# RWKV recurrence on TensorE: the older unit's carry products between those of the newer unit's second z, and its first solution products ahead of the newer unit's first X and Y

## The chip, the cores and the metric

The kernel runs on one core of one Trainium2 chip. The metric is the device time of one execution in microseconds, here the median of three runs.

## The reference, cut to what matters

Two transformer blocks over 256 tokens of width 1024. The second block's first layer is an RWKV-7 time mix with 16 heads of 64; its recurrence is the part that the change touches:

```python
def wkv7(r, w, k, v, a, b):
    # S_t = S_{t-1} diag(w_t) + (S_{t-1} a_t) b_t^T + v_t k_t^T ;  y_t = S_t r_t
    def step(S, inp):
        r_t, w_t, k_t, v_t, a_t, b_t = inp
        sa = jnp.einsum('bhvk,bhk->bhv', S, a_t)
        S = S * w_t[:, :, None, :] + sa[..., None] * b_t[:, :, None, :] + v_t[..., None] * k_t[:, :, None, :]
        y = jnp.einsum('bhvk,bhk->bhv', S, r_t)
        return S, y
```

All else (feed-forwards, sparse and window attention, projections) is dense products and stands as it is.

## The kernel before

The recurrence is done in chunks: the 256 tokens are two stretches of 128, the 16 heads four groups of four, and a unit is one stretch of one group. So there are eight units, u = 0 to 7. For each unit a triangular system of 128 by 128 a head is solved; the kernel inverts its two 64 by 64 diagonal blocks by doubling and then solves in two halves.

The doubling has five levels n = 0 to 4. A level is: `pe_z(u, n)`, eight 64 by 64 products into the PSUM bank gp (line 2831); a copy of z to SBUF by ScalarE, `act_z` (line 3054); `pe_xy(u, n)`, products of z with the two inverses so far, X (line 2873) and Y (line 2877) into acc; and `dve_x` and `dve_y` on VectorE (lines 3172 and 3179), which put the new blocks of X and Y in their place. The next z waits for `dve_x`.

The solution of a unit follows its last level: `pe_rhs` (lines 2889 and 2892) builds the right side; `pe_u_first` (line 2902, four products) gives the upper half of u, copied by ScalarE in `act_u` (line 3063); `pe_carry` (line 2910, four products) multiplies it into the lower half's right side, added by VectorE in `dve_carry` (line 3187); `pe_u_second` (line 2918) gives the lower half, and `pe_y_first` and `pe_y` (lines 2929 to 2950) the output. Each of these is for the older unit u - 1 and stands in TensorE's stream between the levels of the newer unit u. The stream is written out by hand in the loop of `pe_core`, and each engine runs its own list in that order; semaphores tie them together. `pe_z_beside` (lines 2831 and 2845) already holds two kinds of products head by head: the newer unit's z 0 and the older one's last Y. `pe_columns` (line 2783) transposes the next unit's rows, and the two ScalarE copies of line 3035 take them.

A product of 64 by 64 uses one quarter of the array. With "row half" for the 64 partitions that are read and "column half" for those that are written: z and X use the two crossed quarters, Y the two straight ones, `pe_u_first` the quarter of the second row half and first column half, `pe_carry` that of the first row half and first column half. In the profile each product of f32 is two rows on PE, so eight products are x16 and four are x8.

Of the kernel before, what the change touches and what calls it, by code (L numbers as in the profile page):

```python
# [33 lines left out]
HD = 64  # L34
# [40 lines left out]
HALF = P // 2  # L75
# [101 lines left out]
def build(nc, a, out):  # L177
    with ExitStack() as ctx:
# [3 lines left out]
        def ps(name, shape):  # L182
            return ctx.enter_context(nc.psum_tensor(name, shape, F32))
# [26 lines left out]
        acc = ps("acc", [P, NT, D])  # L210
# [9 lines left out]
        def rows(slot):  # L220
            return arena[slot][:, :].rearrange("p (t d) -> p t d", t=NT)
# [1962 lines left out]
        class TimeMix:  # L2184
# [711 lines left out]
            def pe_u_first(self, T, u):  # L2896
# [5 lines left out]
                    mm = T.e.matmul(acc[0:HALF, s, m * HD:(m + 1) * HD], self.y_inv[s][HALF:P, m, :], self.rhs_buf[s][HALF:P, m, :], start=True, stop=True)  # L2902
                mm.then_inc(*T.one(self.u))

            def pe_carry(self, T, u):

                s = u % 2
                T.e.wait_ge(self.u_done, 2 * u + 1)
                for m in range(4):
                    mm = T.e.matmul(acc[0:HALF, s, 512 + m * HD:512 + (m + 1) * HD], self.mt[s][0:HALF, m, 0, 0:HALF], self.u_buf[s][0:HALF, m, :], start=True, stop=True)  # L2910
                mm.then_inc(*T.one(self.carry))

            def pe_u_second(self, T, u):

                s = u % 2
                T.e.wait_ge(self.carry_done, u + 1)
                for m in range(4):
                    mm = T.e.matmul(acc[HALF:P, s, m * HD:(m + 1) * HD], self.y_inv[s][0:HALF, m, :], self.rhs_buf[s][0:HALF, m, :], start=True, stop=True)
                mm.then_inc(*T.one(self.u))
# [49 lines left out]
            def pe_core(self, T):  # L2969
                self.pe_columns(T, 0)  # L2970
                self.pe_v_token(T, 1, range(0, 1))
                self.pe_pairs(T, 0, 0)
                self.pe_pairs(T, 0, 1)
                self.pe_v_token(T, 1, range(1, 2))
                self.pe_a_mat(T, 0)
                self.pe_v_token(T, 1, range(2, 3))
                self.pe_z(T, 0, 0)
                self.pe_v_token(T, 1, range(3, 4))
                self.pe_xy(T, 0, 0)
                self.pe_z(T, 0, 1)  # L2980
                self.pe_xy(T, 0, 1)
                self.pe_columns(T, 1)
                self.pe_z(T, 0, 2)
                self.pe_xy(T, 0, 2)
                for u in range(1, self.UNITS):
                    self.pe_z(T, u - 1, 3)
                    self.pe_pairs(T, u, 0)
                    self.pe_xy(T, u - 1, 3)
                    self.pe_pairs(T, u, 1)
                    self.pe_z(T, u - 1, 4)  # L2990
                    self.pe_a_mat(T, u)
                    self.pe_rhs(T, u - 1)
                    self.pe_z_beside(T, u)
                    if u + 1 < self.UNITS:
                        self.pe_columns(T, u + 1)
                    self.pe_xy(T, u, 0)
                    self.pe_u_first(T, u - 1)
                    self.pe_z(T, u, 1)
                    self.pe_carry(T, u - 1)
                    self.pe_xy(T, u, 1)  # L3000
                    self.pe_u_second(T, u - 1)
                    self.pe_z(T, u, 2)
                    self.pe_y_first(T, u - 1)
                    self.pe_xy(T, u, 2)
                    self.pe_y(T, u - 1)
                last = self.UNITS - 1
                y = rows(7)[:, 0, :]
                self.pe_z(T, last, 3)
                T.e.wait_ge(self.g2_loaded, 64)
                T.e.wait_ge(self.y_done, last)  # L3010
                self.pe_gate(T, 0, 0)
                self.pe_xy(T, last, 3)
                self.pe_gate(T, 0, 1)
                self.pe_z(T, last, 4)
                self.turn.pe_wide(T, 0, 0, self.spare_bank(0), y, (self.y_rows, 1))
                self.pe_xy(T, last, 4)
                self.turn.pe_wide(T, 0, 1, self.spare_bank(1), y, (self.y_rows, 2))
                self.pe_rhs(T, last)
                self.pe_out_part(T, 0, 0, range(0, 1))
                self.pe_u_first(T, last)  # L3020
                self.pe_out_part(T, 0, 0, range(1, 2))
                self.pe_carry(T, last)
                self.pe_out_part(T, 0, 0, range(2, 3))
                self.pe_u_second(T, last)
                self.pe_out_part(T, 0, 0, range(3, 4))
                self.pe_y_first(T, last)
                self.pe_y(T, last)
# [1024 lines left out]
```

## Time and profile before

| | |
|---|---|
| median of 3 runs | 1386.43 us (1385.94 to 1387.81) |
| profiled execution, its own time | 1387.97 us |
| its span | 1386.2 us |
| PE busy | 1358.7 us, 98% |
| DVE, ACT, POOL busy | 836.2, 700.0, 59.1 us |
| the recurrence | about 784 to 910 us from the span's start |

The span is the time from the first to the last instruction of the profiled execution; the time outside it is 1.8 us. PE is TensorE's matmul, PEld its weight load, DVE VectorE, ACT ScalarE, POOL GpSimd. A row's `[0.36 <-PE acc L2902]` says that the engine sat idle for 0.36 us before it and what released it.

### The profile page before, as it was taken

The page shows a single profiled execution, that of the slowest core. Times are in us where ns is not written, and L with a number is a line of the kernel's source. Part 1 is how long each engine was busy: PE and PEld are TensorE (multiplying, and loading weights), DVE is VectorE, ACT ScalarE, POOL GpSimd, SP SyncE. Part 2 cuts the span into 40 slices and gives each one's busy share as a digit, 9 for nine tenths or more (in the row PEclk, how much of TensorE's full clock was granted, in tenths as well). Part 3 has the DMA queues.
Part 4 walks back from the last instruction along what each step waited for, and adds up shares of the span by engine and source line. Part 5 has one row for each costly group of instructions (what it writes and reads, how often), then busy time and mean ns, then how long its engine had stood idle before and what let it go on. Part 6 is the DMA issues. An engine that isn't in the chain of part 4 may idle for free.

```text
span 1386.2 us, 23874 instructions
## 1 busy us (share of the span) xinstructions
PE 1358.7 (98%) x8959; PEld 1112.5 (80%) x8959; DVE 836.2 (60%) x1211; ACT 700.0 (50%) x1128; POOL 59.1 (4%) x59
## 2 busy tenths in 40 slices
PE   9999999999999999999999999899999999999999
PEld 7888877778888878888787687678888887888887
DVE  5455577875755465445784666565555677555554
ACT  5444456675465464444553554335444566644443
POOL 0000000000000000000001121210000010000000
DMA  8655546566454565555362101315555651265552
GB/s 290 220 182 182 182 145 199 166 189 200 160 166 153 148 205 193 195 189 197 119 197 76 62 4 34 113 46 169 182 192 183 224 176 52 85 213 187 183 190 107
DMA packets 145681, 220.26 MB, mean 159 GB/s; under 512 B 16776, under 2 KB 65310, under 8 KB 145472
## 3 DMA queue, kind: packets, MB, share of 16 engines
q1 hardware_dynamic: 145600, 219.14, 48.5%
q8 instruction: 56, 0.92, 0.3%
q14 instruction: 25, 0.20, 0.1%
HBM read 218.04 MB, written 1.05 MB: 158 GB/s over the span
## 4 chain that ended last, share of the span: by engine, by line
PE 90%; DVE 5%; ACT 3%; issue 1%; POOL 1%; DMA 0%; SPq 0%; POOLq 0%; ACTq 0%; DVEq 0%
PE acc L291 12%; PE acc L293 12%; PE acc L292 12%; PE gp L291 12%; PE gp L293 12%; PE gp L292 12%; PE gp L2831 1%; PE tp L969 1%; PE acc L2873 1%; DVE sb_w_lo L280 1%; ACT sb_arena L407 1%; ACT sb_xa_hi L460 1%; PE acc L1314 1%; ACT sb_w_hi L264 1%; PE tp L291 1%
## 5 line engine op out<-in xcount | busy, mean ns | idle before, releaser
L280 DVE TENSOR_TENSOR sb_w_lo<-sb_raw,sb_w_hi 128x1024 fp32r<-128x1024 f32 (+1 forms) x380 | 451.6, 1215 | 205.2 <-ACT sb_w_hi L264 203.5
L264 ACT ACTIVATE sb_w_hi<-sb_raw 128x1024 fp32r<-128x1024 f32 (+1 forms) x380 | 388.0, 1053 | 207.8 <-PE acc L293 106.8
L291 PE MATMUL gp<-sb_w_hi,sb_xa_hi 128*128 128x512 f32 (+1 forms) x752 | 298.4, 397 | 2.6 <-DVE sb_w_lo L280 1.0
L293 PE MATMUL gp<-sb_w_lo,sb_xa_hi 128*128 128x512 f32 (+1 forms) x752 | 291.6, 388 | 0.0
L292 PE MATMUL gp<-sb_w_hi,sb_xa_lo 128*128 128x512 f32 (+1 forms) x752 | 291.2, 387 | 0.0
L291 PEld LDWEIGHTS gp<-sb_w_hi,sb_xa_hi 128*128 128x128 f32 x752 | 141.3, 188 | 34.8 <-DVE sb_w_lo L280 3.7
L293 PEld LDWEIGHTS gp<-sb_w_lo,sb_xa_hi 128*128 128x128 f32 x752 | 141.2, 188 | 29.5
L292 PEld LDWEIGHTS gp<-sb_w_hi,sb_xa_lo 128*128 128x128 f32 x752 | 141.5, 188 | 27.1 <-issue 0.5
L291 PE MATMUL acc<-sb_w_hi,sb_mid_hi 128*128 128x512 f32 x400 | 156.2, 390 | 0.0
L293 PE MATMUL acc<-sb_w_lo,sb_mid_hi 128*128 128x512 f32 x400 | 155.8, 389 | 0.0
L292 PE MATMUL acc<-sb_w_hi,sb_mid_lo 128*128 128x512 f32 x400 | 155.6, 389 | 0.0
L820 DVE SCALAR_TENSOR_TENSOR sb_arena<-gp,sb_stat,sb_arena 128x256 f32<-128x256 f32 x44 | 19.6, 480 | 134.9 <-ACT sb_arena L797 134.9
L291 PE MATMUL acc<-sb_w_hi,sb_xa_hi 128*128 128x512 f32 (+1 forms) x240 | 94.9, 395 | 1.6 <-DVE sb_xa_lo L492 1.6
L797 ACT ACTIVATE sb_arena<-gp,sb_stat 128x256 f32<-128x256 f32 x44 | 18.9, 471 | 148.4 <-PE gp L293 148.4
L293 PE MATMUL acc<-sb_w_lo,sb_xa_hi 128*128 128x512 f32 (+1 forms) x240 | 91.9, 383 | 0.0
L292 PE MATMUL acc<-sb_w_hi,sb_xa_lo 128*128 128x512 f32 (+1 forms) x240 | 91.7, 382 | 0.0
L293 PEld LDWEIGHTS acc<-sb_w_lo,sb_mid_hi 128*128 128x128 f32 x400 | 75.1, 188 | 15.7
L292 PEld LDWEIGHTS acc<-sb_w_hi,sb_mid_lo 128*128 128x128 f32 x400 | 75.1, 188 | 15.4
L291 PEld LDWEIGHTS acc<-sb_w_hi,sb_mid_hi 128*128 128x128 f32 x400 | 75.1, 188 | 15.4
L420 POOL TENSOR_TENSOR sb_stat<-sb_stat,sb_half 128x1 f32<-128x1 f32 x26 | 16.0, 617 | 928.5 <-DVE sb_stat L411 928.5
L291 PEld LDWEIGHTS acc<-sb_w_hi,sb_xa_hi 128*128 128x128 f32 x240 | 45.1, 188 | 12.1 <-issue 3.4
L293 PEld LDWEIGHTS acc<-sb_w_lo,sb_xa_hi 128*128 128x128 f32 x240 | 45.1, 188 | 9.1
(427 smaller groups left out, 1791.1 us busy)
## 6 DMA issues: line engine op xcount, KB each, us to landing
sb_raw<-in_ffn_w SPq DMA_DIRECT2D x264, 256.0 KB, 4.3
sb_raw<-in_mlp_w SPq DMA_DIRECT2D x256, 256.0 KB, 2.9
sb_raw<-in_w_in SPq DMA_DIRECT2D x72, 256.0 KB, 3.2
sb_raw<-in_a_w_rkv SPq DMA_DIRECT2D x48, 256.0 KB, 4.0
sb_raw<-in_xattn_w_kv SPq DMA_DIRECT2D x32, 256.0 KB, 3.7
sb_raw<-in_w_out SPq DMA_DIRECT2D x16, 256.0 KB, 3.2
sb_raw<-in_xattn_w_q SPq DMA_DIRECT2D x16, 256.0 KB, 3.0
sb_raw<-in_xattn_w_o SPq DMA_DIRECT2D x16, 256.0 KB, 3.0
```

Source lines behind the costliest of these rows:

```text
L264: A.e.activation(w_hi[:, s, :, 0:n], raw[:, r, :, 0:n], ACT.Copy).then_inc(hi_done, 1)
L280: V.e.tensor_tensor(w_lo[:, s, :, 0:n], raw[:, r, :, 0:n], w_hi[:, s, :, 0:n].bitcast(F32), ALU.subtract).then_inc(lo_done, 1)
L291: e.matmul(dst, xh, wh, start=start, stop=False)
L292: e.matmul(dst, xl, wh, start=False, stop=False)
L293: return e.matmul(dst, xh, wl, start=False, stop=stop)
L407: A.e.activation(junk, src(t), ACT.Square, accum_out=self.st[:, t:t + 1]).then_inc(*A.one(self.squared))
L420: G.e.tensor_tensor(self.st[:, t:t + 1], self.st[:, t:t + 1], half[:, 0:1], ALU.pow).then_inc(*G.one(self.ready))
L460: A.e.activation(x[0][:, k, t * P:(t + 1) * P], tp[:, k // 4, (k % 4) * P:(k % 4 + 1) * P], ACT.Copy, scale=gains[:, gain + k:gain + k + 1 ...
L797: A.e.activation(self.silu[:, t, 0:256], gp[:, t, 0:256], ACT.Silu, scale=self.norm.st[:, t:t + 1]).then_inc(self.acted, 1)
L820: V.e.scalar_tensor_tensor(self.mid_rows[:, t, 0:256], gp[:, t, 256:512], self.norm.st[:, t:t + 1], self.silu[:, t, 0:256], ALU.mult, ALU. ...
L969: mm = T.e.transpose(tp[:, b, (2 * j + t) * P:(2 * j + t + 1) * P], self.mid_rows[:, t, at:at + P], ident)
L1314: mm = T.e.matmul(self.side(n)[:, j * self.KEYS[t]:(j + 1) * self.KEYS[t]], q, kk, start=True, stop=True)
```

## The change

`pe_u_first(u - 1)` goes from behind `pe_xy(u, 0)` to ahead of it. `pe_z(u, 1)` and `pe_carry(u - 1)` become one function that issues, head by head, the two z products and then the one carry product, behind the waits of both. Both edits are for u = 1 to 7; the solution of unit 7, behind the loop, is as before. No product is added or taken away.

```diff
+            def pe_carry_head(self, T, u, m):
+
+                s = u % 2
+                return T.e.matmul(acc[0:HALF, s, 512 + m * HD:512 + (m + 1) * HD], self.mt[s][0:HALF, m, 0, 0:HALF], self.u_buf[s][0:HALF, m, :], start=True, stop=True)
+
             def pe_carry(self, T, u):
 
-                s = u % 2
                 T.e.wait_ge(self.u_done, 2 * u + 1)
                 for m in range(4):
-                    mm = T.e.matmul(acc[0:HALF, s, 512 + m * HD:512 + (m + 1) * HD], self.mt[s][0:HALF, m, 0, 0:HALF], self.u_buf[s][0:HALF, m, :], start=True, stop=True)
+                    mm = self.pe_carry_head(T, u, m)
                 mm.then_inc(*T.one(self.carry))
+
+            def pe_z_carry(self, T, u):
+
+                self.pe_z_waits(T, u, 1)
+                T.e.wait_ge(self.u_done, 2 * (u - 1) + 1)
+                for m in range(4):
+                    z = self.pe_z_head(T, u, m)
+                    carry = self.pe_carry_head(T, u - 1, m)
+                    if m == 3:
+                        z.then_inc(*T.one(self.z[u % 2]))
+                        carry.then_inc(*T.one(self.carry))
...
                     if u + 1 < self.UNITS:
                         self.pe_columns(T, u + 1)
+                    self.pe_u_first(T, u - 1)
                     self.pe_xy(T, u, 0)
-                    self.pe_u_first(T, u - 1)
-                    self.pe_z(T, u, 1)
-                    self.pe_carry(T, u - 1)
+                    self.pe_z_carry(T, u)
                     self.pe_xy(T, u, 1)
```

On TensorE, in an odd unit of the loop, the stretch from the columns to z 1 is this before (2783 columns, 2873 and 2877 X and Y of level 0, 2902 `pe_u_first`, 2831 z):

```order
L2783 MATMUL tp<-sb_consts,sb_arena 128x128 x4
L2873 MATMUL acc<-sb_shadow 64x64 [waits rwkv_z_done1,rwkv_first_y]
...
L2877 MATMUL acc<-sb_shadow 64x64 x2
L2902 MATMUL acc<-sb_gain_b,sb_arena 64x64 [waits rwkv_rhs_done,rwkv_inv_y_done0]
L2902 MATMUL acc<-sb_gain_b,sb_arena 64x64 x3
L2831 MATMUL gp<-sb_shadow,sb_shade 64x64 [waits rwkv_x_done1]
```

And this of the changed kernel:

```order
L2783 MATMUL tp<-sb_consts,sb_arena 128x128 x4
L2902 MATMUL acc<-sb_gain_b,sb_arena 64x64 [waits rwkv_rhs_done,rwkv_inv_y_done0]
L2902 MATMUL acc<-sb_gain_b,sb_arena 64x64 x3
L2873 MATMUL acc<-sb_shadow 64x64 [waits rwkv_z_done1,rwkv_first_y]
...
L2877 MATMUL acc<-sb_shadow 64x64 x2
L2831 MATMUL gp<-sb_shadow,sb_shade 64x64 [waits rwkv_u_done,rwkv_x_done1]
```

The four products of `pe_u_first` now stand ahead of X and Y, with nothing of the older unit between X and Y and z 1, and z 1 waits for a second semaphore.

On TensorE, z 1 and the carry up to X and Y of level 1 in the same unit before:

```order
L2831 MATMUL gp<-sb_shadow,sb_shade 64x64 [waits rwkv_x_done1]
L2831 MATMUL gp<-sb_shadow,sb_shade 64x64 x7
L2910 MATMUL acc<-sb_gain_b,sb_arena 64x64 [waits rwkv_u_done]
L2910 MATMUL acc<-sb_gain_b,sb_arena 64x64 x3
L2873 MATMUL acc<-sb_shadow 64x64 [waits rwkv_z_done1,rwkv_inv_y_done1]
```

And of the changed kernel, where the carry's products are on line 2908 (the second and third pairs read as the first):

```order
L2831 MATMUL gp<-sb_shadow,sb_shade 64x64 [waits rwkv_u_done,rwkv_x_done1]
L2831 MATMUL gp<-sb_shadow,sb_shade 64x64
L2908 MATMUL acc<-sb_gain_b,sb_arena 64x64
...
L2831 MATMUL gp<-sb_shadow,sb_shade 64x64 x2
L2908 MATMUL acc<-sb_gain_b,sb_arena 64x64
L2873 MATMUL acc<-sb_shadow 64x64 [waits rwkv_z_done1,rwkv_inv_y_done1]
```

The carry has no stretch of its own any more; X and Y of level 1 follow the last pair at once in the stream. The lists of ScalarE, VectorE, GpSimd and the DMA queues keep their order.

## Rows read from the trace of the kernel before

**Rows 1.** The page, its first part: busy us, share, instructions.

```profile
span 1386.2 us, 23874 instructions
PE 1358.7 (98%) x8959; PEld 1112.5 (80%) x8959; DVE 836.2 (60%) x1211; ACT 700.0 (50%) x1128; POOL 59.1 (4%) x59
```

**Rows 2.** Windows, a unit's period: us, engines' busy time, PEclk, DMA share, GB/s.

```profile
811.00:824.00 13.00, 12.61 (x352) 10.74 (x350) 9.52 (x20) 7.11 (x18) 2.52 (x2) 1.00 0.01 3
```

**Rows 3.** Timeline of PE, unit 3, 825.9 to 827.7: start, duration, instruction.

```profile
825.98 0.60 PE L2783 MATMUL tp<-sb_consts,sb_arena 128*128 128x128 f32 x4
826.51 0.27 PE L2873 MATMUL acc<-sb_shadow 64*64 64x64 f32 x2
...
826.98 0.22 PE L2877 MATMUL acc<-sb_shadow 64*64 64x64 f32 x2
827.02 0.63 PE L2902 MATMUL acc<-sb_gain_b,sb_arena 64*64 64x64 f32 x8
```

**Rows 4.** Timeline of PE, unit 3, 827.7 to 829.5.

```profile
827.74 0.56 PE L2831 MATMUL gp<-sb_shadow,sb_shade 64*64 64x64 f32 x12
...
828.14 0.28 PE L2831 MATMUL gp<-sb_shadow,sb_shade 64*64 64x64 f32 x4
828.22 0.57 PE L2910 MATMUL acc<-sb_gain_b,sb_arena 64*64 64x64 f32 x7
828.89 0.27 PE L2873 MATMUL acc<-sb_shadow 64*64 64x64 f32 x2
```

**Rows 5.** Timeline of DVE, unit 3: last Y of unit 2, X 0, carry, X 1.

```profile
825.74 0.31 DVE L3179 COPY_PREDICATED sb_arena<-sb_levels,acc 128x128 f32<-128x128 uint8 x1
827.23 0.45 DVE L3172 COPY_PREDICATED sb_shadow<-sb_levels,acc 128x128 f32<-128x128 uint8 x1 [1.19 <-PE acc L2873]
...
828.83 0.41 DVE L3187 TENSOR_TENSOR sb_gain_b<-sb_gain_b,acc 64x256 f32<-64x256 f32 x1 [0.85 <-PE acc L2910]
829.61 0.29 DVE L3172 COPY_PREDICATED sb_shadow<-sb_levels,acc 128x128 f32<-128x128 uint8 x1 [0.37 <-PE acc L2873]
```

**Rows 6.** Timeline of ACT, unit 3: second columns copy, u, z 1.

```profile
826.71 0.62 ACT L3035 ACTIVATE sb_arena<-tp 128x512 f32<-128x512 f32 x1
827.68 0.38 ACT L3063 ACTIVATE sb_gain_b<-acc 64x256 f32<-64x256 f32 x1 [0.36 <-PE acc L2902]
828.47 0.28 ACT L3054 ACTIVATE sb_shadow<-gp 128x128 f32<-128x128 f32 x1 [0.41 <-PE gp L2831]
```

**Rows 7.** Timeline of PE, unit 3's z 0 beside the last Y, first and last of eight steps.

```profile
824.86 0.27 PE L2831 MATMUL gp<-sb_shadow,sb_shade 64*64 64x64 f32 x2
824.87 0.27 PE L2845 MATMUL acc<-sb_arena,sb_gain_b 64*64 64x64 f32 x2
...
825.29 0.25 PE L2831 MATMUL gp<-sb_shadow,sb_shade 64*64 64x64 f32 x2
```

**Rows 8.** Timeline of ACT, DVE and PE, unit 7 (no columns): levels 0 and 1.

```profile
882.92 0.29 ACT L3054 ACTIVATE sb_shadow<-gp 128x128 f32<-128x128 f32 x1 [0.23 <-PE gp L2831]
882.98 0.30 DVE L3179 COPY_PREDICATED sb_arena<-sb_levels,acc 128x128 f32<-128x128 uint8 x1 [0.22 <-PE acc L2845]
883.35 0.27 PE L2873 MATMUL acc<-sb_shadow 64*64 64x64 f32 x2 [0.47 <-ACT sb_shadow L3054]
885.29 0.28 ACT L3054 ACTIVATE sb_shadow<-gp 128x128 f32<-128x128 f32 x1 [0.42 <-PE gp L2831]
885.72 0.27 PE L2873 MATMUL acc<-sb_shadow 64*64 64x64 f32 x2
```

**Rows 9.** Chain that ended last, its two longest "issue" pieces here; windows ahead of each.

```profile
851.56 1.60 issue
888.89 0.89 issue
849.00:850.00 1.00, 1.00 (x34) 0.67 (x32) 0.42 (x3) 0.57 (x1) 0.00 (x0) 1.00 1.03 373
887.00:888.00 1.00, 1.00 (x30) 0.93 (x28) 1.00 (x1) 0.56 (x2) 0.00 (x0) 1.00 0.99 356
```

## The prediction, made before the changed kernel ran

> **What bounds the kernel now.** I read the page first: PE is busy 1358.7 of 1386.2 us [rows 1], and the kernel is TensorE's almost everywhere. The recurrence needs a closer look. A unit's period there is about 13 us, PE counts as busy for 12.61 of them, and the granted clock is 1.00 (the 2.4 GHz level) [rows 2]. That looks like an engine at its limit, but a row of a 64 by 64 product lasts 0.22 to 0.27 us and starts 0.06 us behind the one ahead of it, so its drain covers short waits. What bounds must be read from starts, so I went to the timelines of unit 3.
>
> The loop of one level is a ring over three engines. X and Y 0 start at 826.51 [rows 3]; VectorE takes X from 827.23 to 827.68 [rows 5]; z 1 starts at 827.74 [rows 4]; ScalarE copies it from 828.47 to 828.75 [rows 6]; X and Y 1 start at 828.89 [rows 4]. Everything of the older unit stands in the pauses of this ring. Two pauses matter.
>
> The pause between X and Y 0 and z 1: from 826.98 TensorE has only `pe_u_first`, whose eight rows run from 827.02 to 827.65 [rows 3], that is, the last starts 0.63 - 0.22 = 0.41 later, at 827.43. z 1 waits until 827.74 for VectorE. `pe_u_first` is free there, with 0.3 us to spare.
>
> The pause between z 1 and X and Y 1: the carry's last row starts at 828.22 + 0.57 - 0.22 = 828.57 and the next row would be possible 0.06 later, at 828.63, but X and Y 1 start at 828.89, 0.14 behind the end of ScalarE's copy. So the carry is free as well, with 0.26 us to spare. The chain of waits names such carry rows as the step ahead of X and Y 1; unit 7 shows that it is the copy. There X and Y 0 start at 883.35 with nothing ahead of them in the stream, 0.14 behind the end of the copy of z 0 (882.92 + 0.29 = 883.21), and X and Y 1, with the carry ahead, again 0.15 behind a copy (885.29 + 0.28 = 885.57, start 885.72) [rows 8].
>
> The one place of this stretch without a pause is the front of X and Y 0. Their z was copied long before, the columns' rows run from 825.98 for 0.60 us and X and Y 0 follow at 826.51 [rows 3]; the last of the columns' eight rows starts some 0.2 us earlier. TensorE's own stream sets that start.
>
> **The change part by part.** `pe_u_first` goes from a pause to the place without one. Its eight rows are 0.41 us from first to last start, so eight steps of 0.059 us are 0.47 us. Its wait, the older unit's last Y, ends at 825.74 + 0.31 = 826.05 [rows 5], before the columns have run out, so it does not wait itself in units 1 to 6. X and Y 0 start 0.47 us later, and VectorE's X, z 1, its copy and all behind it with them, since each waits for the one before. The bounds are 0.41 us (first to last start alone) and 0.51 us (X and Y 0's eight steps with the entry of the next group, 826.51 to 827.02). I take 0.48.
>
> In unit 7 there are no columns. The last Y is in place at 883.28 [rows 8]; two semaphores are waited for, so `pe_u_first` starts some 0.14 us later, at 883.42, and X and Y 0 at 883.89 instead of 883.35: 0.54 us.
>
> `pe_carry` leaves its own stretch. This removes eight steps from a pause that is set by the copy, so it is worth nothing: the cover was z 1's copy, and it is still there. What the new mixture costs z 1 is bounded by the same kind of mixture, z 0 beside the last Y: its eight steps go from 824.86 to 825.29, 0.061 us each, with four quarters in use [rows 7]. z alone takes 0.058 a step, from 827.74 (twelve rows and four, the last start at 828.14 + 0.28 - 0.22 = 828.20, that is 0.46 over eight steps). Nothing to 0.03 us; I take nothing.
>
> The Trainium skill ("TensorE: Matmul & The Clock Gate", The mechanism) speaks against the mixture: a weight load overlaps products in flight only where the row group is another one. The carry and the z product next behind it both read the first row half, so by that rule each carry product would stand alone and z 1's group would grow by eight steps, about 7 x 0.47 = 3.3 us more in all. The trace's mixture of z 0 and the last Y also puts products of one row half behind each other and keeps 0.061 us a step, so the sum follows the trace.
>
> A second semaphore ahead of z 1: z 1 waited for VectorE's X alone and started 0.06 us behind its end. X and Y, which wait for two, start 0.14 us behind theirs. The added wait costs 0.08 us if it is the number of semaphores that makes the difference, nothing if it is the engine that is waited for (ScalarE there, VectorE here). The second semaphore itself is early: with `pe_u_first` ahead of X and Y 0, ScalarE can copy u as soon as it has ended the columns at 827.33 [rows 6], from about 827.36 to 827.74, and z 1 would start at 827.74 + 0.48 = 828.22. If that cover of 0.5 us were gone, z 1 would wait for u, and the unit with it. I take 0.08.
>
> What comes earlier gains nothing. VectorE's carry waited 0.85 us for PE and ended 0.37 us before X 1 [rows 5]; it now ends earlier relative to X 1, and X 1 waits for PE as before. `pe_u_second` and `pe_y` had their inputs in time. GpSimd's masks and the weight chunks that are split in the units start from the same ring and shift with it.
>
> Sum: 7 x 0.48 = 3.4 with 0.06 more in unit 7, and 7 x 0.08 = 0.6: 4.0 us. Against it stands one place where time may be taken back. TensorE stops in mid-group for 1.60 us at 851.56 and for 0.89 us at 888.89, where no semaphore is waited for, and ahead of each stop the DMA engines are full (share 1.03 and 0.99) [rows 9]. I read these as instructions that came late behind bursts of loads. The first stop lies in unit 5 ahead of that unit's edit and its burst starts from the recurrence's own progress, so both shift together. The second burst starts before unit 7's edit and ends by itself; if the stop ends when the burst lets it, unit 7's 0.54 us vanish in it. I take 0.3 of it. The Trainium skill ("Runtime: NRT & Kernel Launch", Instruction fetch mechanics) says that instructions are streamed in blocks of 256 over a DMA queue of the sequencer's own and that this is mostly hidden; by that nothing would be taken back and the sum would be 4.0.
>
> So 3.6 to 3.7 us more. Against the profiled execution that is a span of 1386.2 + 3.6 = 1389.8 and a time of 1387.97 + 3.6 = 1391.6. This execution lies 1.54 above the median of the runs shown, so the forecast for the median is 1386.43 + 3.6 = 1390.0.
>
> **The rivals.**
>
> - *TensorE's stream is the limit* (faster). If the unit's 13 us were so many steps of PE, as a busy time of 12.61 suggests [rows 2], the place of `pe_u_first` would not matter, and the carry's eight own steps would be gone: 7 x 0.47 = 3.3 us less, 1383.1. It decides from the point where the 0.26 us ahead of X and Y 1 are PE's and not a wait. Against it stand the 0.14 us behind the copy, alike with and without a carry ahead.
> - *The bursts are met otherwise* (no change by measure). If TensorE, later in both places, finds its instructions there, the two stops of 2.49 us go, and 4.0 - 2.5 = 1.5 us are left: 1387.9. For it: they are the largest stops that no semaphore explains. Against: ahead of the first, nothing moves relative to its burst.
> - *Half of the insertion is covered* (no change by measure). If the 0.2 us between the columns' last start and X and Y 0 are a change of the array's shape that the small products of `pe_u_first` take over, and the second wait is free, a unit loses 0.28: 7 x 0.28 = 2.0, 1388.4. Against: `pe_u_first` needs the same entry behind the columns.
> - *The mixture is slow* (slower still). If the carry's products do add eight steps to z 1, 3.6 + 3.3 = 6.9: 1393.3. The steps of rows 7 speak against it.
>
> **How the numbers follow.** 0.2% of this kernel is 2.8 us, about what a measurement of it can tell from no change. Forecast 0.60, of which 0.08 lies below 2.8 us (insertion 0.41, no second wait); PE as the limit 0.10; bursts met otherwise 0.12; half covered 0.13; slow mixture 0.05. Slower: 0.52 + 0.05 = 0.57. Within: 0.08 + 0.12 + 0.13 = 0.33. Faster: 0.10. The forecast's own range is 1389.3 (7 x 0.41) to 1390.8 (7 x 0.54 + 0.6). The whole range leaves out PE as the limit and the slow mixture, 0.15 in all, and takes in both cases of no change with some tenths for the runs' scatter: 1387.2 to 1391.1.
>
> **What would show it.** In the changed kernel's unit 3, the columns' last rows should be followed by the eight rows of line 2902 and X and Y 0 about 0.48 us later relative to the columns; from X and Y 0 to z 1 PE should stand idle with no row in between, and z 1 start about 0.14 behind VectorE's X. z 1 with the carry should take eight steps of about 0.06, its copy start 0.73 behind z 1's start as before, and X and Y 1 start 0.14 behind the copy. From the columns' start to X and Y 1's start a unit should grow by about 0.56 us, seven times, and the stop at 888.89 shrink. The forecast is wrong if X and Y 0 start as early as before, if X and Y 1 start closer behind z 1, or if the stops near 851 and 888 change by a microsecond.

## The result, and the profile after

| | before | changed |
|---|---|---|
| median of 11 runs | 1386.35 us (1385.94 to 1389.27) | 1390.27 us (1388.73 to 1392.52) |
| ratio, 95% interval | | 1.0024 [1.0015, 1.0034] |
| profiled execution, its own time | 1387.97 us | 1388.81 us |
| its span | 1386.2 us | 1387.0 us |

The change costs 3.9 us by the medians and 3.3 by the ratio, 2.1 to 4.7 by its interval. The two profiled executions differ by 0.8 us only; why is told below.

The page of the changed kernel, first part:

```profile
span 1387.0 us, 23881 instructions
PE 1355.7 (98%) x8959; PEld 1109.6 (80%) x8959; DVE 836.7 (60%) x1211; ACT 699.6 (50%) x1128; POOL 59.1 (4%) x59
```

The same products, and PE counts as busy for 3.0 us less in a kernel that takes longer [rows 1]: the pauses grew. A window of 13 us in the recurrence shows it, 11.78 of them busy where it was 12.61 [rows 2]:

```profile
811.00:824.00 13.00, 11.78 (x327) 9.89 (x324) 9.51 (x20) 6.58 (x16) 2.51 (x2) 1.00 0.01 3
```

PE in unit 3 of the changed kernel, from the last columns to X and Y 1 (rows of X and Y between left out):

```profile
826.63 0.60 PE L2783 MATMUL tp<-sb_consts,sb_arena 128*128 128x128 f32 x4
827.16 0.62 PE L2902 MATMUL acc<-sb_gain_b,sb_arena 64*64 64x64 f32 x7
827.56 0.27 PE L2873 MATMUL acc<-sb_shadow 64*64 64x64 f32 x1
827.62 0.22 PE L2902 MATMUL acc<-sb_gain_b,sb_arena 64*64 64x64 f32 x1
...
828.85 0.27 PE L2831 MATMUL gp<-sb_shadow,sb_shade 64*64 64x64 f32 x2 [0.55 <-DVE sb_shadow L3186]
828.86 0.27 PE L2908 MATMUL acc<-sb_gain_b,sb_arena 64*64 64x64 f32 x1
...
829.31 0.22 PE L2831 MATMUL gp<-sb_shadow,sb_shade 64*64 64x64 f32 x2
829.32 0.22 PE L2908 MATMUL acc<-sb_gain_b,sb_arena 64*64 64x64 f32 x1
830.00 0.27 PE L2873 MATMUL acc<-sb_shadow 64*64 64x64 f32 x2 [0.46 <-ACT sb_shadow L3068]
```

DVE and ACT beside it: X 0, the carry, X 1; the copies of u and of z 1:

```profile
828.35 0.44 DVE L3186 COPY_PREDICATED sb_shadow<-sb_levels,acc 128x128 f32<-128x128 uint8 x1 [1.66 <-PE acc L2873]
...
829.62 0.41 DVE L3201 TENSOR_TENSOR sb_gain_b<-sb_gain_b,acc 64x256 f32<-64x256 f32 x1 [0.54 <-PE acc L2908]
830.72 0.29 DVE L3186 COPY_PREDICATED sb_shadow<-sb_levels,acc 128x128 f32<-128x128 uint8 x1 [0.69 <-PE acc L2873]
```

```profile
827.87 0.38 ACT L3077 ACTIVATE sb_gain_b<-acc 64x256 f32<-64x256 f32 x1
829.58 0.28 ACT L3068 ACTIVATE sb_shadow<-gp 128x128 f32<-128x128 f32 x1 [1.33 <-PE gp L2831]
```

From the start of the columns' last four rows to X and Y 0 it was 825.98 to 826.51, 0.53 us [rows 3]; now it is 826.63 to 827.56, 0.93. X 0 started 0.72 us behind the first row of X and Y [rows 3, 5] and now starts 0.79 behind it, since that first row slips ahead of the last row of `pe_u_first` (827.56 and 827.62) and the others don't. That is 0.47 us together. From X 0's end to z 1 it is 0.06 as before, from z 1 to X and Y 1 1.15 as before (827.74 to 828.89 [rows 4], 828.85 to 830.00). The price is all at the front; two pauses of 0.55 and 0.46 us now stand empty where the older unit's products were.

All seven units grow by 0.45 to 0.47 us from their columns or, in unit 7, from the pause ahead of it, to X and Y 1: 3.2 us. In the profiled pair most of this is hidden. The execution of before had the stop at 851.56 [rows 9]: from X and Y 0 of unit 4 to those of unit 5 it took 15.16 us, where e5 below, with the same stream up to there and no stop, took 13.29, so the stop cost it 1.87. The changed one also began the recurrence 0.28 us earlier (first X at 786.84, before 787.12), and some 0.3 us went in the stop near 889. So 3.24 - 1.87 - 0.28 - 0.29 = 0.8. The longest "issue" piece of the chain in the recurrence is now

```profile
889.88 0.71 issue
```

and there is none near 851. None of the eleven other profiles of this study has the stop near 851 either, those with the order of before among them; the profiled execution of before, 1.54 us above the first median, is the only one that had it. So its absence is not the change's doing.

### The profile page after: what moved, and what is told of

The parts are those of the page before. It is cut to its first block, busy times and chain, and to the rows that moved or that the text cites. A ratio compares the mean times of both kernels' runs of the same rounds, so it can differ in the third digit from the quotient of the medians.

```text
span 1387.0 us, 23881 instructions
## 1 busy us (share of the span) xinstructions
PE 1355.7 (98%) x8959; PEld 1109.6 (80%) x8959; DVE 836.7 (60%) x1211; ACT 699.6 (50%) x1128; POOL 59.1 (4%) x59
## 4 chain that ended last, share of the span: by engine, by line
PE 90%; DVE 5%; ACT 3%; issue 1%; POOL 1%; DMA 0%; SPq 0%; POOLq 0%; ACTq 0%; DVEq 0%
PE acc L291 12%; PE gp L291 12%; PE acc L293 12%; PE acc L292 12%; PE gp L293 12%; PE gp L292 12%; PE gp L2831 1%; PE tp L969 1%; PE acc L2873 1%; DVE sb_w_lo L280 1%; PE acc L1314 1%; PE tp L291 1%; ACT sb_arena L407 1%; ACT sb_xa_hi L460 1%; PE tp L293 1%
```

## The experiments

Times in each table row are medians of 5 to 11 runs, the ratio is against the kernel before on the same chip. A difference "by the ratio" below is the ratio less one, times the median of before (1386.5 to 1386.7).

| run | median us | ratio, 95% interval |
|---|---|---|
| e1, first products ahead alone | 1389.34 | 1.0022 [1.0013, 1.0031] |
| e2, mixture alone | 1392.26 | 1.0033 [1.0020, 1.0046] |
| e3, first products twice | 1392.43 | 1.0049 [1.0037, 1.0062] |
| e4, carry twice | 1388.88 | 1.0011 [1.0002, 1.0020] |
| e5, before with late gn loads | 1392.66 | 1.0042 [1.0029, 1.0055] |
| e6, changed with late gn loads | 1398.14 | 1.0073 [1.0060, 1.0085] |
| e7, other order of waits | 1385.44 | 0.9992 [0.9984, 1.0001] |
| e8, columns split | 1387.17 | 1.0003 [0.9994, 1.0011] |
| e9, changed with other order | 1388.59 | 1.0017 [1.0008, 1.0027] |
| e10, order and split | 1385.35 | 0.9992 [0.9983, 1.0001] |
| e11, e7 again | 1385.30 | 0.9992 [0.9982, 1.0001] |

**e1, the first products ahead alone.**

```diff
+                    self.pe_u_first(T, u - 1)
                     self.pe_xy(T, u, 0)
-                    self.pe_u_first(T, u - 1)
                     self.pe_z(T, u, 1)
```

> The kernel before with pe_u_first alone moved ahead of X and Y 0; z 1 and the carry stay apart. Ring theory (the pauses hide the older unit's products, the front of X and Y 0 hides nothing): all of the change's loss is here, 7 x 0.45 to 0.48 = 3.2 to 3.4 us more than before; in unit 3 columns to X and Y 1 takes 3.86 us, as in the changed kernel, against 3.41 before. Rival (TensorE's stream of steps is the limit): the place does not matter, as before within 0.5 us. Rival (the mixture is what costs): as before.

PE in its unit 3:

```profile
828.59 0.60 PE L2783 MATMUL tp<-sb_consts,sb_arena 128*128 128x128 f32 x4
829.12 0.62 PE L2902 MATMUL acc<-sb_gain_b,sb_arena 64*64 64x64 f32 x7
829.52 0.27 PE L2873 MATMUL acc<-sb_shadow 64*64 64x64 f32 x1
...
831.96 0.27 PE L2873 MATMUL acc<-sb_shadow 64*64 64x64 f32 x2 [0.18 <-ACT sb_shadow L3054]
```

0.93 us at the front and 831.96 for X and Y 1, 2.44 behind X and Y 0, exactly as in the changed kernel (827.56 to 830.00). The whole loss is this edit's, 3.1 us by the ratio; the mixture is worth nothing either way. TensorE's stream as the limit is ruled out.

All times of this profile lie some 2 us later than in the changed kernel's for a reason that the edit can't have made: TensorE's granted clock fell long before the recurrence. The same window in e1 and in before:

```profile
245.00:250.00 5.00, 5.00 (x20) 4.17 (x19) 4.65 (x14) 1.69 (x3) 0.00 (x0) 0.66 0.55 204
```

```profile
245.00:250.00 5.00, 5.00 (x28) 4.22 (x28) 4.65 (x14) 2.75 (x5) 0.00 (x0) 1.00 0.55 198
```

0.66 is a mixture of the 2.4 and 1.2 GHz levels. The profiles of e2 and e8 have the same fall. In these three the first X of the recurrence starts at 788.81 to 788.93, in the ten others at 786.77 to 787.35, so this fall cost some 1.8 us.

**e2, the mixture alone.**

```diff
-                    self.pe_u_first(T, u - 1)
                     self.pe_xy(T, u, 0)
+                    self.pe_u_first(T, u - 1)
                     self.pe_z_carry(T, u)
```

> The changed kernel with pe_u_first back behind X and Y 0; the carry is still issued between the products of z 1, so z 1 waits for ScalarE's copy of u. Ring theory: z 1 starts 0.05 us behind the end of that copy (828.06 in the trace before) instead of at 827.74, so 0.37 us a unit, 2.6 us more than before; from z 1 to X and Y 1 it stays 1.15 us. Rival (TensorE's stream is the limit): eight steps fewer a unit, 3.3 us less than before. Rival (the mixture is slow): z 1 to X and Y 1 grows by up to 0.47 us, 5.9 us more than before.

The copy of u (ACT) and the start of z 1 and of X and Y 1 (PE) in its unit 3:

```profile
830.41 0.38 ACT L3077 ACTIVATE sb_gain_b<-acc 64x256 f32<-64x256 f32 x1 [0.36 <-PE acc L2902]
```

```profile
830.94 0.27 PE L2831 MATMUL gp<-sb_shadow,sb_shade 64*64 64x64 f32 x2 [0.56 <-ACT sb_gain_b L3077]
...
832.11 0.27 PE L2873 MATMUL acc<-sb_shadow 64*64 64x64 f32 x2 [0.42 <-ACT sb_shadow L3068]
```

z 1 waits for u, and starts 0.15 us behind the copy's end, not 0.05: 0.47 us a unit instead of 0.37. The mixed group itself is as fast as z alone. The measured loss, 4.6 us by the ratio, is more than 7 x 0.47 = 3.3. Its profile shows what else there was. The early fall of the clock makes 1.8 us (first X at 788.93 instead of 787.12). A second fall, to 0.83 from 880 to 890 where before it was 1.00, goes with 1.5 more: X and Y 0 of unit 7 come 16.54 us behind those of unit 6, not 14.57 + 0.47. Units 3 and 4 take 0.5 more in their later levels, unexplained. The stop near 889 gives 0.9 back: from X and Y 2 to X and Y 3 of unit 7 it is 4.31 us instead of 5.17. Together, 3.3 + 1.8 + 1.5 + 0.5 - 0.9 = 6.2 us above the profiled execution of before without its stop (1387.97 - 1.87 = 1386.1) gives 1392.3, and this execution took 1392.26. The other four runs have no profile; the two shortest, 1390.04 and 1390.09, are the two with a mean granted clock of 1.000.

**e3, the first products twice.** `for m in list(range(4)) * (2 if u < self.UNITS - 1 else 1)` in `pe_u_first` of the changed kernel.

> The changed kernel with the four products of pe_u_first issued twice in units 1 to 7 (the same result is written again). Ring theory: eight more steps at the place without a pause, 7 x 0.47 = 3.3 us more than the changed kernel, so about 7.2 us more than before, and VectorE's wait ahead of X 0 grows by 0.47 each. Rival (half of the insertion is covered by what stands ahead of X and Y 0): the second helping costs more than the first did, the first 0.28 and the second 0.47 a unit.

In its unit 3 the columns' last rows start at 828.01, X and Y 0 at 829.41: 1.40 us, 0.47 more than with one helping. First and second cost the same, so nothing of the first is covered. The loss follows the dose: 6.8 us by the ratio and 5.7 by the medians, where 14 x 0.47 are 6.6. The two differ because two of the six runs, at a mean granted clock of 0.995, took 1396.3 and 1396.4 us, and the four others, at 1.000, 1391.9 to 1392.5.

**e4, the carry twice.** The same loop in `pe_carry` of the kernel before.

> The kernel before with the carry's four products issued twice in units 1 to 7, behind z 1 and ahead of X and Y 1. Ring theory: the first eight steps are free and 0.26 us are left in that pause, so the second eight steps cost 0.47 - 0.26 = 0.21 us a unit, 1.5 us more than before. Rival (the carry's steps are on the path, as the chain of waits shows them): 0.47 a unit, 3.3 us more. Nothing lost at all would say that the pause is longer than its starts show.

```profile
828.16 0.56 PE L2831 MATMUL gp<-sb_shadow,sb_shade 64*64 64x64 f32 x12
...
828.65 0.86 PE L2910 MATMUL acc<-sb_gain_b,sb_arena 64*64 64x64 f32 x12
829.31 0.27 PE L2873 MATMUL acc<-sb_shadow 64*64 64x64 f32 x2
829.32 0.27 PE L2877 MATMUL acc<-sb_shadow 64*64 64x64 f32 x1
829.35 0.22 PE L2910 MATMUL acc<-sb_gain_b,sb_arena 64*64 64x64 f32 x1
829.40 0.22 PE L2873 MATMUL acc<-sb_shadow 64*64 64x64 f32 x1
829.41 0.22 PE L2910 MATMUL acc<-sb_gain_b,sb_arena 64*64 64x64 f32 x1
...
830.19 0.62 PE L2918 MATMUL acc<-sb_gain_b,sb_arena 64*64 64x64 f32 x7
830.59 0.27 PE L2831 MATMUL gp<-sb_shadow,sb_shade 64*64 64x64 f32 x1
```

```profile
829.72 0.41 DVE L3187 TENSOR_TENSOR sb_gain_b<-sb_gain_b,acc 64x256 f32<-64x256 f32 x1 [1.33 <-PE acc L2910]
830.10 0.29 DVE L3172 COPY_PREDICATED sb_shadow<-sb_levels,acc 128x128 f32<-128x128 uint8 x1
```

X and Y 1 start 1.15 us behind z 1 (828.16 to 829.31), as before, though the carry has not run out: its last three rows start between those of X and Y, which begin in other quarters of the array. So not even twice the carry delays the first rows of X and Y 1, and the chain of waits, which names it, is misleading there. The time is lost by another way. VectorE's carry starts 1.56 us behind z 1 instead of 1.09, and it stands ahead of X 1 in VectorE's list: X 1 starts at 830.10, 0.79 behind X and Y 1 instead of 0.72. `pe_u_second`, which waits for VectorE's carry, starts at 830.19, 0.06 behind its end, and z 2 stands behind it in the stream. X and Y 2 so come 2.57 us behind X and Y 1 instead of 2.29. Later pauses take part of it back: from the first X of unit 0 to X and Y 1 of unit 7 it is 97.61 us, where before has 98.59 with the 1.87 of its stop, so 0.9 us more and not the 1.5 expected. The measured 1.5 by the ratio holds more than that: six of the eleven runs had a mean granted clock under 1.000 and a median of 1389.1, the five at 1.000 one of 1387.35, and in the profile, one of the six, the clock is 0.89 from 880 to 890. That the number fits the expected 1.5 is luck.

**e5 and e6, the gn loads one unit later.** `sp.wait_ge(self.y_done, self.GROUPS + 1)` instead of `self.GROUPS`, in the kernel before and in the changed one.

> The kernel before with the two gn loads (1 MB) started one unit later, when y of unit 4 is done. Theory (the 1.60 us stop at 851.56 is instructions that came late behind this burst, in some executions): no stop near 851; if other stops do not take its place, the median is that of before or up to 1.6 us lower. Rival (the stop has another cause): it stands where it stood, time as before.

> The changed kernel with the same later gn loads. If the stops of late instructions are what lifts the changed kernel's times above the 3.2 us that its seven units show, the median falls by up to 1.6 us against the changed kernel and the loss against before is near 3.2. If they are not, it stays at 3.9 us above before.

Both expectations failed: the loads were now late themselves. The chain of e5 holds

```profile
859.99 4.99 DMA sb_arena<-in_a_gn_b
```

and the window of this wait and the next one show TensorE's clock:

```profile
860.00:870.00 10.00, 4.94 (x92) 3.94 (x92) 3.88 (x8) 1.58 (x4) 0.00 (x0) 0.79 0.31 107
870.00:880.00 10.00, 9.83 (x260) 8.86 (x258) 5.49 (x13) 4.34 (x12) 4.19 (x3) 0.87 0.01 3
```

VectorE waited for this load until 864.98, and TensorE, which waited for VectorE, stood still from 862.24 to 867.68. The granted clock is 0.79 in the window of this stop and 0.87 in the next. As a test of the stop near 851 the pair says nothing, since the stop is absent from all profiles but that of before anyway.

**e7 and e11, the other order of the waits.**

```diff
+                T.e.wait_ge(self.z_done[s], LEVELS * i + n + 1)
                 if n == 0:
                     T.e.wait_ge(self.first_y, 2 * (u + 1))
                 else:
                     T.e.wait_ge(self.inv_y_done[s], LEVELS * i + n)
-                T.e.wait_ge(self.z_done[s], LEVELS * i + n + 1)
```

> The kernel before with the two waits ahead of every X and Y group in the other order: first z's copy, then the last Y (or first Y). Theory (of two waits, the one that is written last costs 0.14 us from its engine's end to TensorE's start when it is the late one, 0.06 when it is written first): X and Y 1 start 0.06 us behind the copy of z 1 instead of 0.14, as do the levels that the copy gates, 8 units with 1 to 4 such levels, 0.7 to 2.5 us less than before. Rival (the 0.14 us belong to two waits in any order, or to ScalarE as the releaser): as before.

> The kernel of e7 once more, to narrow its interval: 0.8 to 1.0 us under before if the effect is real, no difference if the first five rounds were chance. In its trace X and Y 1 again start 0.05 to 0.06 us behind the copy.

The copy of z 1 and X and Y 1 in e7's unit 3:

```profile
827.97 0.28 ACT L3054 ACTIVATE sb_shadow<-gp 128x128 f32<-128x128 f32 x1 [0.40 <-PE gp L2831]
```

```profile
828.30 0.27 PE L2873 MATMUL acc<-sb_shadow 64*64 64x64 f32 x2
```

0.05 us behind the copy instead of 0.14 [rows 4, 6]. Of two waits ahead of a product, the one written last costs 0.09 us more when it is the late one. 22 runs in two sets lie 1.0 and 1.2 us under before in the median (1386.47 and 1386.46 there) and their fastest, 1385.02 and 1384.77, 0.9 under the fastest of before (1385.94 and 1385.66). The traces agree: from the first X of unit 0 to X and Y 1 of unit 7 it is 95.80 and 95.81 us, and in before 98.59, of which 1.87 are the stop's, so 0.9 less. Each interval just reaches 1.0001, so by the times the gain is likely, not certain.

**e8 and e10, the columns split.** Of the eight transposes four stay ahead of X and Y 0, two go behind `pe_u_first`, two behind the carry, and ScalarE's second columns copy behind that of z 1; e10 has e7's order as well.

> The kernel before with the other use of the same pauses: of the next unit's eight transposes four stay ahead of X and Y 0, two go behind pe_u_first and two behind the carry (ScalarE's second copy of them goes behind that of z 1). Ring theory: the front of X and Y 0 loses four transposes, 0.45 us, until z's copy gates it (0.5 us earlier at most), and the pauses of 0.3 and 0.26 us take two each: up to 0.4 us a unit for six units, 1 to 2.4 us less than before. Rival (every change between the whole array and its quarters costs a drain): the gain is used up, as before or slower.

> The kernel before with both: the other order of the waits and the columns split. The split alone won 0.11 us a unit (X and Y 0 0.43 earlier, but 0.21 and 0.12 given back in the two pauses that now overflow), the order 0.09. If they add, 0.15 to 0.2 us a unit, 1 to 1.5 us under before; X and Y 0 starts 0.05 behind z 0's copy. Rival: in the pause of the carry the transposes now set the start of X and Y 1, the order wins nothing there, and the sum is that of the order alone, 0.8 us.

```profile
827.58 0.27 PE L2878 MATMUL acc<-sb_shadow 64*64 64x64 f32 x2
```

```profile
828.09 0.63 PE L2907 MATMUL acc<-sb_gain_b,sb_arena 64*64 64x64 f32 x8
828.65 0.44 PE L2787 MATMUL tp<-sb_consts,sb_arena 128*128 128x128 f32 x2
829.02 0.51 PE L2836 MATMUL gp<-sb_shadow,sb_shade 64*64 64x64 f32 x10
```

The first row is X and Y 0. They start 0.59 us behind the columns' start (826.99) instead of 1.03, which shows the front from the other side: what leaves it is won. z 1 then comes 1.44 instead of 1.23 us later and X and Y 1 1.27 instead of 1.15, as each pause overflows. A unit is 0.11 us shorter. Six such units are 0.6 us, less than the runs' scatter (interval 0.9994 to 1.0011), and the time does not show them. In e10 these three distances are the same as in e8, so in the pause that the transposes fill the order wins nothing, as its rival said.

**e9, the changed kernel with the other order.**

> The changed kernel with the other order of the two waits ahead of X and Y. If the order is worth the same wherever the copy gates, X and Y 1 start 0.05 us behind the copy of z 1 (1.06 behind z 1 instead of 1.15) and the kernel is about 0.8 us under the changed one, so 2.4 to 3.1 us above before: the loss at the front of X and Y 0 is not touched by it. Rival (the second wait of the mixed group is part of the loss and the orders interact): more than 1.5 us back.

X and Y 1 start 1.06 us behind z 1, and the median is 1.7 us under the changed kernel's; the ratios differ by 0.0007, 1.0 us, with intervals that overlap. The loss against before stays, 2.4 us.

## Why the prediction was right, and where a term was off

- **The ring and its pauses: right.** e1 has the whole loss, e3 its dose, e8 the reverse in its trace.
- **The insertion, 0.48 us a unit: right.** 0.47 measured, in e1, e3 and the changed kernel. In unit 7 I had 0.54 and it was 0.45: `pe_u_first` started at 883.96, 0.05 behind the last Y's end (883.91), not 0.14.
- **The carry and the mixture at nothing: right.** z 1's first and last steps start 0.46 us apart with the carry (828.85 to 829.31) as without (827.74 to 828.20), and e1 without the mixture equals the changed kernel. (My 0.058 us a step for z alone divided this 0.46 by eight; between eight steps there are seven distances, 0.066 in both kernels.) The reason that I gave was half right: I took X and Y 1 to be held by the copy with 0.26 us of room for the carry. e4 shows that the room does not end there.
- **The second wait, 0.08 us a unit, 0.6 in all: wrong.** It cost nothing. I had read 0.14 against 0.06 us as the number of semaphores; it is which of them is written last. In `pe_z_carry` the late one, X, is written first. e2, where the late one is u and is written last, has the 0.15, and e7 takes the 0.09 away.
- **0.3 us taken back in the second stop: about right.** The shift was 1.09 us at X and Y 1 of unit 7 (885.72 to 886.81) and 0.80 behind the stop (889.78 to 890.58). From X and Y 2 to X and Y 3 of unit 7 it was 5.17 us before, 4.93 in the changed kernel and 4.63 in e1, so 0.2 to 0.5, one execution each. That the stops are instructions that came late is not shown.
- **The first stop stays: wrong for the profile.** It went from 1.60 us to nothing, which is one of the signs that I had named for the forecast being wrong, and the sign of the rival "the bursts are met otherwise". The sign was badly chosen: the stop was in the profiled execution of before alone and is absent in e7 and e11 too, whose order of products is that of before. Against the rival also stand the seven lengthened units and the time, 1390.27 for its 1387.9.
- **The sum, and some luck.** By the corrected terms it is 6 x 0.47 + 0.45 = 3.3 less 0.2 to 0.5 for the second stop, about 3.0, where I had 3.6. The ratio says 3.3 [2.1, 4.7] and the medians 3.9, the fastest runs 2.8. That 3.6 came so close to 3.9 is luck: the 0.6 us of the second wait, which do not exist, stood in for a loss that I had not forecast. Part of that loss is most likely the granted clock. The six runs of the changed kernel at a mean granted clock of 1.000 have a median of 1389.84, the 39 such runs of before, out of 73 in the three sets of the experiments, one of 1386.49, 3.35 less. A mean of 0.996 or less stands in 6 of the 33 runs of the changed kernel, e1 and e9, at 1390.75 to 1392.59 us, and in none of the 73 of before. But 1391.11 at 1.000 and 1392.52 at 0.999 are high too, so the clock does not explain every run, and that the insertion makes its falls more frequent is likely and not shown.

## What to carry to other kernels

In a ring over several engines, ask of each group of the slower stream whether it stands in a pause or at the one place where the stream itself sets the next start: the same four products cost nothing behind X and Y and 0.47 us ahead of them. Read pauses from starts, not from PE's busy share, and don't take the last row ahead of a start for what held it. Where two waits stand ahead of one product, write the one that comes last first; it was worth 0.09 us at each such start here.

## What the runs showed of the hardware that I had not expected

- Products in different quarters of the array do not start in the order of the stream: X's first row starts at 827.56, ahead of the last row of `pe_u_first` at 827.62, and in e4 carry rows start among those of X and Y. The Trainium skill ("TensorE: Matmul & The Clock Gate", The mechanism) has products in program order in start and end; these rows show short overtaking, and for this case they decide.
- In the same section the Trainium skill has a weight load overlap products in flight only where the row group is another one. The mixture's eight steps, with two of three products in the same row half, take 0.46 us from first to last start, 828.85 to 829.31, as z alone did, and show no such cost.
- Behind the stop of 5.4 us in e5 TensorE's granted clock is 0.79 and 0.87 in windows of 10 us. It also fell without such a stop: to 0.83 and 0.89 in 880 to 890 in e2 and e4, and to 0.66 in 245 to 250 in e1, e2 and e8. In e1 TensorE was busy for 4.37 of the 5 us ahead of that fall, in before for the same 4.37 us, and there the clock stayed at 1.00, as it did in the changed kernel's profile with its pauses of half a microsecond. What decides it is not shown.
